# Laying out a Mamba group's outputs by pairs of chunks (four additions of 256 columns for two of 512), with a new order of the instructions

### What is the reference?

```python
def mamba2_mixer(h, in_proj, conv_w, conv_b, dt_bias, A_log, D, gnorm, out_proj):
    ...
    y = ssd_chunked(xs, dt, A, Bm, Cm) + xs * D.astype(jnp.float32)[:, None]
    y = y.reshape(b, s, SSM_INNER).astype(h.dtype)
    y = group_rms_norm(y * jax.nn.silu(z), gnorm, SSM_GROUPS)
    return y @ out_proj

def ssd_chunked(x, dt, A, Bm, Cm):
    ...
    y_off = jnp.einsum("bclgn,bcgepn->bclgep", Cc, prev) * jnp.exp(a_cum)[..., None]
    y = (y_diag + y_off).reshape(b, c * L, h, p)
    return y[:, :s]
```

### What does the change do?

One PSUM bank now holds two chunks (256 tokens) of all 256 channels of the group, in place of four chunks of 128 channels; the matmuls are the same 32, in another order. VectorE's `yd` becomes four instructions of 256 columns a group in place of two of 512, since the factor `D` is a column per 128 channels. `yz` stays at two instructions a group of 512 columns, now as two rows of 256. ScalarE's squares run over one channel half and all four chunks, so both now wait for the second `yz`. The order strings of all five engines are new.

```diff
     "PE": """
-iiiiiiiiiiiiisiissssiiiiiiisisiissssssssssssissisissiissiiissssssiiiisssssisiissiiissssiiissssiiisssssisiissiissssssssoos
...
+iiiiiiiiiissiiisiissiiiiiissiisissssssssssssssiiissiiissssississiiiissssissiissiissssissiiissiiissssssiiissiissssssssooo
...
     "DVE": """
-ehhhhhhhhhhchhcchccchcccchhcchhhhhhhhccckcccccccccssccccccccccccssbbsbcbcyyyyssssbsbbcbyyyggysscccssbcccbbscgccbyyysycsc
...
+ehhhhhhhhccccccchhhhhhhhhccckcchhhhhhhccccccccccccssccccccccccccbbsbbssyyysyyysssbsbcbbcyycysyyysssccccbcccbccbsbggyyyys
...
-    ytmp_ = sb("ytmp", [128, TB], F32)
+    ytmp_ = sb("ytmp", [128, 2, 256], F32)
...
-    y_v = event("y_v", product(RB, R8, R2, R2))
+    y_v = event("y_v", product(RB, R8, R2, R3))
...
-            for j in R2:
-                yb = y_bank(b, j)
-                pe.bank(yb, y_v.of(b, g, j, 0))
-                for t in R4:
-                    prev = prevB[:, g * 256:(g + 1) * 256] if t == 0 else mid[:, t - 1, :]
+            for t in R4:
+                yb = y_bank(b, t // 2)
+                if t % 2 == 0:
+                    pe.bank(yb, y_v.of(b, g, t // 2, 1))
+                prev = prevB[:, g * 256:(g + 1) * 256] if t == 0 else mid[:, t - 1, :]
+                for j in R2:
+                    cs = slice(j * 256 + (t % 2) * 128, j * 256 + (t % 2) * 128 + 128)
                     for k in R2:
                         for hp in R2:
                             i = 2 * j + hp
                             lhs, rhs = ((xtok[:, t, i * 64:(i + 1) * 64], Wt), (prev[:, i * 64:(i + 1) * 64], Cs))[k]
-                            last = e.matmul(ps[hp * 64:(hp + 1) * 64, yb, t * 128:(t + 1) * 128], lhs, rhs[:, t, i * 128:(i + 1) * 128],
+                            last = e.matmul(ps[hp * 64:(hp + 1) * 64, yb, cs], lhs, rhs[:, t, i * 128:(i + 1) * 128],
                                             start=(k == 0), stop=(k == 1))
-                last.then_inc(*y_mm.by(b, g, j))
+                if t % 2 == 1:
+                    last.then_inc(*y_mm.by(b, g, t // 2))
...
+                act.wait_ge(*y_v.of(b, g, 1, 2))
                 for c in R2:
-                    act.wait_ge(*y_v.of(b, g, c, 1))
                     e.activation(msq[:, c, :], ybuf[:, 2 * g + c, :], AF.Square).then_inc(*sq_a.by(b, g, c))
...
-                for j in R2:
-                    dve.wait_ge(*y_mm.of(b, g, j))
-                    if j == 1:
-                        dve.wait_ge(*y_v.of(b, g, 0, 1))
-                    elif n:
-                        dve.wait_ge(*y_v.of(*GROUPS[n - 1], 1, 1))
-                    e.scalar_tensor_tensor(ytmp, xcb[:, g % 2, j, :], C("Dc", 2 * g + j), ps[:, y_bank(b, j), :], OP.mult, OP.add).then_inc(*y_v.by(b, g, j, 0))
-                    yield "yd", b, g, j
-                    dve.wait_ge(*y_v.of(b, g, j, 0))
+                for h in R2:
+                    ts = slice(h * 256, h * 256 + 256)
+                    yb = y_bank(b, h)
+                    dve.wait_ge(*y_mm.of(b, g, h))
+                    n = GROUPS.index((b, g))
+                    if h == 1:
+                        dve.wait_ge(*y_v.of(b, g, 0, 2))
+                    elif n:
+                        dve.wait_ge(*y_v.of(*GROUPS[n - 1], 1, 2))
+                    for j in R2:
+                        e.scalar_tensor_tensor(ytmp[:, j, :], xcb[:, g % 2, j, ts], C("Dc", 2 * g + j), ps[:, yb, j * 256:(j + 1) * 256],
+                                               OP.mult, OP.add).then_inc(*y_v.by(b, g, h, j))
+                        yield "yd", b, g, h, j
+                    dve.wait_ge(*y_v.of(b, g, h, 1))
                     dve.wait_ge(*sil.of(b, g, 5))
-                    e.tensor_tensor(ybuf[:, 2 * g + j, :], ytmp, ybuf[:, 2 * g + j, :], OP.mult).then_inc(*y_v.by(b, g, j, 1))
-                    yield "yz", b, g, j
+                    e.tensor_tensor(ybuf[:, 2 * g:2 * g + 2, ts], ytmp, ybuf[:, 2 * g:2 * g + 2, ts], OP.mult).then_inc(*y_v.by(b, g, h, 2))
+                    yield "yz", b, g, h
```

More of the change, by code:

```diff
@@ L200 @@
     "PE": """
[L201 to L209, removed]
@@ L210 @@
-fffaafffaaffffaffffffaffaafaafafaaaffffafaaafffaffaxxfaafafffaaaffaffaaafaffffffaaafafxfxxaafxxxffnnfnnffafaaafffaafaafa
-aaafaffffaaaafaafafaffffaaaaffaaafaaafffffaafffaffaffffaafaafafaaaffffaaffaaffxxfaafaafafaxxfaaffaafaaffafaaafaffffaaxxx
-ffxxxxffffxfffffffffffffffffffffffffffffffffffffffffffffffffffffffffffffffffffff""",
-    "ACT": """
-hhhhhhhhhhhhhhhcccchhhhhhzzzzzczccscsszzzzzczcccssscbbbgssgsssbgbbgbzzzzzzzssgsgcsscbgcbgbbzzzzzsggccsssscggbbbczzzbzzzc
-sssscgsgcbcgzzbbbzzzzcsssgggccssgcbbgzbzbzzzzssscsgscgcbgbcgzzbbzzzgzssssgsggbbbbbhghghhgghhhhhhhhhhhhfffffffffhfhfffhfh
@@ L216 @@
[L216 to L225, removed]
-    "DVE": """
@@ L242 @@
-fqffvffvffffqvqqquvfufqfqqqufffqqquqqqqqffuufqqfqqffqqqfuqfuqqqffqqqqquuaffaffufqqqfqqqfqfuaauuffffuffmumffmuumffffuumux
-umxmmxxmmmmddddmmmxxmxxxxxxdfdddffffffffuuuffffufffffuuuuffffffffuuffffuuffffufuuufffffffffuuuuuudddddddd""",
+iiiiiiiiiissiiisiissiiiiiissiisissssssssssssssiiissiiissssississiiiissssissiissiissssissiiissiiissssssiiissiissssssssooo
+ssoooooioooioooooffifififffiisffiiffiifsfiisffsisisfisfsffiffisisfsisffsfisisffisffffiisfsfsfsisisfssififffsisisfsisfisf
+sfsififsfisisfisfsifsfsisifffiisfsisfsisfffsisiffsffifisfsisfsisfisfsisfffffsnsssnssnssnaaaasaaaaaaasiaaaaooaaaaaoaaaaoa
@@ new lines @@
+aaaiiaaiaaaoaoaoaaoaaiaiaaaxxaiaaaaiiaaaxaxaaaiaisxaaaxiiaaxxasssixxxsisisxisfffffffffisfsffsffffffsfsifsfsifsffffffffsf
+fiffffffffffffiiffffsfffffffffffsffffsfsfffsfffsisifififfffifsfffffffffffffiffsisisfsifisffsfsiifsfsisisfsffisfffsifsifi
+fsfsfsffsfsiisffisfsiffiisffsisfsisffsfsifffsifffiifsfsfsfsfsffsfsffsnnnnaaaasaaaaaaasiaaaaooaaaaaoaaaaoaaaaiiaaiaaaoaoa
+iaaoaaoaaaaiaisxaaaxaiaaaiaiaaaxaxaaaiaiaaaxaxxaassxixssisxsiisxxiffffffisisffffffsifsffffsffffisifffssifffssfsffsiiffsf
+sifffisfsffiiffisisfisfsisfsiisffffisffifsfsfsisfsfsisfsifffifsffiffisisfffffsfisifsisfsffffffffsfisffsfsisififfsfffsfsf
@@ new lines @@
+iffiffsffsfsfsfffsffsfsffsfffffsffffffffsffffooooffffffoooofffffffffnnffnnfaaaafaaaaafaaafaffffaaaafffaaffaaafaaffafffaa
+ffaaafffaaaffffffffaffaffaafaafaffaaaffafaaafxxfaafaafffaafxfxffaaffffffaaffaafffafaaafaffaaxxxxfnfnffnnffaaaaaaafaaaaaf
+affffaaffaaffafaaafaaffaaafaffffaafafafffaafffffafaffffaafaafafaaafffffaffaaaffafxxfaaafafaaafafaaafafffaaafffaffxaaxxxx
+fxxxxffffxffffffffffffffffffffffffffffffffffffffffffffffffffffffffffffffffffffff""",
+    "ACT": """
+hhhhhhhhhhhhhchhcchhhhhhczzzszzczczccsszszzzczcccssbbbcssssggsgbbbbzzzzzzsssssccgggbzbczzbbzzzgcsssggssgccbzggcbbzbzzzzc
@@ new lines @@
+bssscssggcggcbzbbzzzzbzssscscgsgccggzzbbzzzbczsssscbsggcgcbzzbzbzzzgsssggssgbbbgbhhhhgghbgghhhhhhhhfffhffffffffhffhfffhh
+ffhhhhhhccffccufzfcscsfscscsfsbubfzbfccbssfscggsfcsgufzbfbgfbccbfssggscscsggubffbzbfcsbcsgfsgcsscggubbfbfzubcsggcsscscsg
+bgzbbccstbcsscsggsggzbbbccsbtcssggscsggzbnbnbnnnnbnsnsnsnggnsnsnngnngbbbqqqqllhlhlhbhgghqghgqqqllhhhllhhhqqlqlqqqllllqql
+lhqhhqhllqqllppddpddhphcphddhhhhhpxcpxxxddcppcddppxdxdpxxzdpdccpxssddsxxcxsxxcxsxszfbfffbbuffcbfsggfsufffsscfsggcuffbbfb
+fubffggcffufffffuffzsfssffssfgfgfcffffcfbbbccffffbuffffufffzggsfcsscuscfcsggfbbbzsfbcssggcfsuscffggcbbfbzbsfggsusffscusc
@@ new lines @@
+gcgcbbbzbsggcsstcssggcbctbbzbssssggsnngngnnnnnnnbnnnnnnbbqqqqlhlhlhlhhgghqggqqqlbhhlllhhhqqhllqqqqllllqqqllhhhqhlqlqllph
+hphhphhhhddppddpccpddpxcxxpxddcppddpxpdzxdxpxcpddpxsxddxsxcsscsscxxxxbfbfzbffcbuffcsffsusffggcffscusfgfgbbbzsbffsscggcuf
+sfcfsfgcgufbbzbffcuffcsbffssccsggsfffzggcbbbcbsssggscscggbbbzggcsccsbffsfcfsffsffggzffbfbfbufcfsbfssggccfscufsffggbfbufb
+zfbfsssfggufsfsfggfbbubffugggbgtfftffffffnnnnnnnnnnnnnfnnfnffffffqqqqllllqqfqqfllffuflqlqfllfqqllqqfqufllfqllfqqllfqquff
+llffuffpfppddfpupddfpfpuddfffppfddpftfpffddpptddpppddddnnnnnnnnnnnfnnfnfnfnffffqqqqllllfqqqqfllffufflqlqfllqqllqqfqqufll
@@ new lines @@
+fllfqqflqlquffllffuffpppfddfppuffddpuppddxxxpxddppddpppddppddddxxxxxxxxxxxxffffuffffuffffuffffuffffuffu""",
+    "DVE": """
+ehhhhhhhhccccccchhhhhhhhhccckcchhhhhhhccccccccccccssccccccccccccbbsbbssyyysyyysssbsbcbbcyycysyyysssccccbcccbccbsbggyyyys
+yyccscsssbcccccccbgccbgbscyyygcycycycsssgcccbccbscbcbyygysysyycccccccsscbgccbcgcbsbgyycycyysscycscsccbscbcccbcbyyyyyyggs
+ssbbsbsbgyyyyyygggoooooohhoofhffhfhhhfhhhffhfhhcccccchfffchcfccckchuhhuhfhfsuffccccccffusccccccssfbfsubbffuubffyyycccscy
+ccyysccufcfffscssccbuuffbubffffgbuccyycgyfycyysccsfcscscccscbguugbffffbubffuyyyyyccyccfcscscccfsscgcsbcgbuubfbfuffyyyyuy
@@ new lines @@
+cyccsccuccsucctctsscscttbttggttbttbttbtctcyycccctyyyccysscccdctttdsssggtddbttbtbttbccyyccyccyycysccsscccggssbdbbddbdyyyy
+nysynnsnssnnsbnnbggbbvyyyqyyyqvvvqqqgghqqqqqoqqoqqqqqqqoqqqqoqqqqhqqhqqqhqqqqaqqqqooaaaommmomhhhhhmchxmchxhhchcmchchhmcc
+hhmcchmcxxmcmkxmsxmccxmcxmcscxccxccxcccsxssbfffbffffbfbuufuffyyyfsyyfcyfcuffuufcfffffsuussccfscfggccubcfffbufbubuffffyyy
+ufyyuyffcccfuffffuufffufuuuudddddssssdsddffbcccfccbcbfggcccccfbcfffffffuufffyfffuuffuuffffufyyyyyfsuffcccccscussfcfcsccc
```

(52 more changed lines are left out.)

### What did one profiled run look like?

The page is one execution under the profiler, slowest core; times in us unless marked ns, Lnnn a source line. Parts: engine busy times, 40 slices in busy tenths (PEclk is TensorE's granted clock), DMA queues, the critical chain, the costliest instruction groups (busy, mean ns, idle before and its releaser), DMA issues.

```text
span 1974.8 us, 33367 instructions; the slowest of 8 cores (1959.6 to 1974.8 us)
## 1 busy us (share of the span) xinstructions
PE 1816.2 (92%) x10024; PEld 835.5 (42%) x10024; DVE 1353.1 (69%) x2029; ACT 1192.5 (60%) x1844; POOL 197.4 (10%) x428
## 2 busy tenths in 40 slices
PE   5687899998889999999899899999988998999999
PEld 2333444444434444444443444434434434443444
DVE  5778578898686765878677666567836864683452
ACT  4678657667768474763758556457536665666330
POOL 1222102111100211011100111101100000000000
PEclk9889889999899999999899899999998999999999
DMA  9999869988544986654783799985531634342544
GB/s 195 213 201 203 219 151 203 236 215 211 137 122 89 170 153 178 191 172 133 170 201 108 181 208 232 213 268 161 155 128 54 190 95 137 107 150 86 160 156 143
DMA packets 112077, 330.51 MB, mean 167 GB/s; under 512 B 14752, under 2 KB 33312, under 8 KB 111904
## 3 DMA queue, kind: packets, MB, share of 16 engines
q1 hardware_dynamic: 90016, 249.02, 40.4%
q0 software_dynamic: 21888, 79.37, 25.5%
HBM read 341.32 MB, written 66.39 MB: 206 GB/s over the span
## 4 chain that ended last, share of the span: by engine, by line
PE 69%; DMA 10%; DVE 8%; issue 6%; ACT 6%; SPq 1%; POOL 0%; DVEq 0%; ACTq 0%; POOLq 0%
PE ps_ps L711 36%; PE ps_ps L911 14%; PE ps_ps L867 5%; DMA w<-sb_ring_fw 3%; PE ps_ps L1044 3%; DMA sb_ring_fw<-w 3%; PE ps_ps L823 1%; PE ps_ps L706 1%; DVE sb_maccw L1547 1%; PE ps_ps L1019 1%; DMA sb_Er<-er_scr 1%; PE ps_ps L1001 1%; DMA sb_ring_mw<-w 1%; DVE sb_faccw L1664 1%; DVE sb_ybuf L1465 1%
## 5 line engine op out<-in xcount | busy, mean ns | idle before, releaser
L711 PE MATMUL ps_ps<-sb_hF,sb_ring_fw 128*128 128x512 bf16 x2464 | 561.7, 382 | 8.2 <-DMA sb_ring_fw<-w 3.7
L711 PE MATMUL ps_ps<-sb_hM,sb_ring_mw 128*128 128x512 bf16 x1536 | 366.0, 385 | 24.9 <-DVE sb_maccw L1547 10.9
L711 PEld LDWEIGHTS ps_ps<-sb_hF,sb_ring_fw 128*128 128x128 bf16 x2464 | 237.8, 99 | 298.6 <-issue 31.9
L911 PE MATMUL ps_ps<-sb_ring_fw,sb_uF 128*128 128x512 bf16 x1408 | 319.7, 379 | 0.0
L1664 DVE SCALAR_TENSOR_TENSOR sb_faccw<-ps_ps,sb_cst,sb_faccw 128x512 f32<-128x512 f32 x352 | 260.7, 748 | 85.2 <-ACT sb_faccw L1310 71.7
L1547 DVE SCALAR_TENSOR_TENSOR sb_maccw<-ps_ps,sb_cst,sb_maccw 128x512 f32<-128x512 f32 x336 | 248.3, 747 | 63.4 <-ACT sb_maccw L1143 40.8
L1310 ACT ACTIVATE sb_faccw<-ps_ps,sb_cst 128x512 f32<-128x512 f32 x176 | 135.9, 777 | 170.0 <-PE ps_ps L711 167.8
L711 PEld LDWEIGHTS ps_ps<-sb_hM,sb_ring_mw 128*128 128x128 bf16 x1536 | 145.4, 99 | 208.7 <-issue 58.4
L911 PEld LDWEIGHTS ps_ps<-sb_ring_fw,sb_uF 128*128 128x128 bf16 x1408 | 133.9, 98 | 162.8 <-issue 11.0
L1678 DVE TENSOR_TENSOR sb_uF<-sb_uF,ps_ps 128x512 bf16<-128x512 bf16 x176 | 117.6, 681 | 67.7 <-PE ps_ps L711 45.6
L867 PE MATMUL ps_ps<-sb_ring_mw,sb_ybuf 128*128 128x512 bf16 x512 | 116.7, 383 | 2.4 <-DMA sb_ring_mw<-w 2.2
(11 more groups left out here) (263 smaller groups left out, 2490.8 us busy)
## 6 DMA issues: line engine op xcount, KB each, us to landing
sb_ring_fw<-w SPq DMA_DIRECT2D x165, 512.0 KB, 4.7
sb_ring_fw<-w POOLq DMA_DIRECT2D x119, 512.0 KB, 9.7
sb_ring_mw<-w SPq DMA_DIRECT2D x116, 512.0 KB, 6.7
w<-sb_ring_fw SPq DMA_DIRECT2D x76, 512.0 KB, 10.9
sb_ring_mw<-w POOLq DMA_DIRECT2D x32, 512.0 KB, 11.2
w<-sb_ring_mw SPq DMA_DIRECT2D x32, 512.0 KB, 11.4
sb_Er<-er_scr SPq DMA_DIRECT2D x28, 512.0 KB, 8.0
sb_xR<-x SPq DMA_DIRECT2D x16, 512.0 KB, 9.0
```

The source lines that it names most:

```text
L711: last = e.matmul(ps[:, bk, :], w[:, kc, :], src[:, kc, :], start=(kc == 0), stop=(kc == 7))
L911: mm = e.matmul(ps[:, bk, :], uF[:, k, t * 128:(t + 1) * 128], w[:, m % 4, :], start=(k == 0), stop=(k == NFC - 1))
```

### What were the times without the change?

| | before |
|---|---|
| time, median of 3 runs | 1972.52 us (1969.33 to 1973.87) |
| profiled execution | 1976.36 us, span 1974.8 us (slowest core) |
| spans of the 8 cores | 1959.6 to 1974.8 us |
| busy, share of the span: TensorE, VectorE, ScalarE | 92%, 69%, 60% |
| chain that ended last: PE, DMA, DVE, issue, ACT | 69%, 10%, 8%, 6%, 6% |

### Faster or slower?

Change in run time: +0.38%.

The changed kernel took 1978.18 us (median) against 1971.69 us for the kernel before it: ratio 1.0038, 95% interval 1.0022 to 1.0054.

What follows compares the result with a forecast made beforehand. The prediction took TensorE to bound the kernel, its work unchanged. Added VectorE work of 13.7 us, costing about 2 us by chain share, plus a little latency was taken as 4 us, giving 1976.5 us, range 1959 to 1993.

Steps and rivals of the forecast that it cites:

- an addition of 256 columns takes 479 ns, so 13.7 us more work: VectorE's additions from PSUM: four of 479 ns replace two of 744, 428 ns more per group, 13.7 us over 32 groups.
- VectorE has 8% of the chain, some 12% of its work, so 13.7 us cost about 2: VectorE's chain share, 158 us of its 1353 busy, prices 13.7 us of added work at about 2 us, 13.7 at worst.
- A little for longer latency: Unsized allowance within the 4 us taken, for longer latency in the first stretch, where VectorE is fullest at 79%.
- Later squares: Both ScalarE squares wait for the last gate product, where ScalarE already waited 29.7 us; TensorE's other programs fill that.
- The strongest rival: New order closes an eighth of TensorE's 120 us idle, bringing 15 us, a time near 1961; faster overall had chance 0.29.

### Why was the prediction right, and which of its terms were wrong?

The prediction named 1976.5 us against 1972.5, slower as the likeliest outcome, because VectorE gets more instructions and TensorE's work stays the same. Measured: 1978.18 against 1971.69 us, a ratio of 1.0038. The direction and the range hold, and so does the cause, as one of two; the cost was forecast at 4 us and came out at about 7.

**The main cause by the slowest core is the added VectorE work of the split additions, about 4 of the 7 us.** Three pairs that differ in little but the split point to it: with the split put alone into the old kernel 1.0014 (0.9993 to 1.0036); in the new layout and the old order 1.0034 with the split and 1.0009 without (one addition of 512 columns, with one channel half's `D` for both); in the new layout and the new order 1.0035 and 1.0011. The differences are 0.14, 0.25 and 0.24%, on average 0.2% or 4 us. The first has an interval that holds zero, and the intervals within the other two pairs overlap. What settles that added VectorE work costs time is the larger dose: with each addition cut into four of 128 columns, in the old layout and order, the ratio was 1.0060 (1.0047 to 1.0072), 10 to 12 us for 23.7 us of VectorE busy time, and TensorE idled 163.9 us in place of 153.4 at the same busy time. The mean of the eight cores' spans agrees for the split in two, put alone into the old kernel: 3.8 us (standard error 0.6).

**That the split is the larger part is shown for the slowest core alone.** By the mean of the eight cores the new layout without the split costs as much: 3.7 us in the old order and 3.5 in the new (standard errors 0.6). In the old order layout and split add up, to 8.0 us; in the new order the split adds only 1.4 (0.8) to the layout's 3.5. The runs also don't separate the work of the additions on VectorE from their later end, on which the gate product and the bank hang: each split makes both larger.

**The step "an addition of 256 columns takes 479 ns, so 13.7 us more work" was mis-sized.** The duration was right: 475 ns measured. But durations of instructions on one engine don't add up here. The second addition starts some 80 ns before the first has ended, so two of 256 columns occupy 0.87 us and one of 512 occupies 0.74: 0.13 us for each further instruction, and 8.3 us of busy time in all (1361.4 against 1353.1) in place of 13.7. The Trainium skill has such a figure in "Vector Engine (DVE) Microarchitecture Reference", section "Measured stream behaviour on trn2", for streams of 32-bit integers: about 75 ns for an instruction after queue overlap. The trace agrees with the overlap and gives 125 to 130 ns for these additions, which read PSUM; the measurement decides.

**The step "VectorE has 8% of the chain, some 12% of its work, so 13.7 us cost about 2" failed.** The rate is four to five tenths: 10 to 12 us for 23.7 with four pieces, and about 4 us for 8.3 with two. The chain of waits picks one path through the execution. The changed kernel's chain gives VectorE 8% again, with 8.3 us more work. Where TensorE, VectorE and ScalarE hand banks to each other in a fixed order, work that is not on the listed chain still moves what stands behind it: with four pieces ScalarE waited 10.8 us more for the gate product (40.5 in place of 29.7). The two errors, too much work and too small a rate, cancelled: about 4 us was the prediction's figure and is the measured one for this part. That agreement is luck.

**"A little for longer latency" was too little, or in the wrong place.** Beside the 4 us some 3 remain. The layout without the added work gave 1.0009 (0.9997 to 1.0021) in the old order, about 2 us by the slowest core and 3.7 by the mean of the cores, so the layout does cost something. Later squares alone gave 1.0001 (0.9986 to 1.0017), so they are not shown to be the cause; the prediction had left them to TensorE's other programs to fill. Which part of the layout costs stays open; no run changed the release of the banks alone.

**The strongest rival, that a new order closes TensorE's idle time and brings 15 us, did not come about.** The new order alone gave 1.0006 (0.9985 to 1.0027), and the changed work took 1.0034 in the old order and 1.0035 in the new. By the mean of the cores the new order costs 2.1 us alone (standard error 0.8), and with the changed work it stands at 4.9 where the old order has 8.0: some 3 us gained, far from 15.

### What carries over to other kernels?

Price a split by what the pieces occupy together, from the timeline of two instructions that follow each other; here the sum of their durations was too high. Don't price added work by its engine's share of the chain: on this VectorE, 66 to 79% busy while the mixer ran and handing buffers on in a fixed order, four to five tenths of the added time arrived at the end, where the share said an eighth. An effect of 0.1 or 0.2% is hidden in the spread of the slowest core. A run with three times the dose brought the split's cost out of it; the mean over all cores scatters less, and showed a second cost, the layout's, that the slowest core had hidden.

### What did the runs show of the hardware?

In these traces a VectorE instruction that waits for nothing starts about 80 ns before the recorded end of the one ahead of it: two additions of 475 ns occupied 0.87 us and not 0.95, four of 342 ns 1.12 us and not 1.37. So the price of one more addition was 125 to 130 ns ((1.12 - 0.744) / 3 and 0.87 - 0.744 by the timeline, 8.3 us / 64 by the busy time), where the durations alone (475 + 475 - 744) would say 206.
